# Weight panels, block choice, output chunks and last gates of a hybrid decoder layer in another order

**Trace summary.** How to read it: one execution, slowest core, us unless ns; L and a number is a source line. 1 busy time by engine, 2 the same in 40 slices (tenths; PEclk the granted TensorE clock), 3 DMA queues, 4 the chain that set the end, 5 groups by cost and what they waited for, 6 DMA issues and landing times.

```text
span 1825.0 us, 30917 instructions; the slowest of 8 cores (1815.5 to 1825.0 us)
## 1 busy us (share of the span) xinstructions
PE 1755.5 (96%) x9712; PEld 878.1 (48%) x9712; DVE 1057.5 (58%) x1977; ACT 731.6 (40%) x1571; POOL 238.7 (13%) x456
## 2 busy tenths in 40 slices
PE   6999999999999999999999998999999999999996
PEld 2444544444644444444555544554454555554442
DVE  1135456556555676555667676765566776547345
ACT  1114333344432332252544454435246655543332
POOL 2111111111111111111111101111110110011110
PEclk9999999999999999999999999999999999999998
DMA  9999998999789899999877966978995565459994
GB/s 161 172 168 160 194 166 139 162 190 168 129 137 152 133 167 190 157 190 174 131 130 131 151 112 124 184 137 172 179 153 93 93 106 93 81 111 187 173 177 92
DMA packets 85596, 270.08 MB, mean 148 GB/s; under 512 B 9408, under 2 KB 12480, under 8 KB 85440
## 3 DMA queue, kind: packets, MB, share of 16 engines
q0 software_dynamic: 67056, 234.45, 78.5%
q1 hardware_dynamic: 18384, 33.64, 5.8%
HBM read 485.70 MB, written 16.78 MB: 275 GB/s over the span
## 4 chain that ended last, share of the span: by engine, by line
PE 86%; DMA 5%; DVE 4%; issue 2%; ACT 2%; DVEq 0%; ACTq 0%; POOLq 0%; SPq 0%
PE pb L589 38%; PE scr L589 35%; DMA ring<-wpk 4%; PE pb L720 3%; PE scr L702 2%; PE scr L668 2%; PE pb L747 2%; PE pb L668 1%; PE pb L742 1%; PE scr L641 1%; DMA KT<-spill 1%; PE scr L704 1%; DVE bm L1142 1%; ACT P L897 0%; DVE tb L993 0%
## 5 line engine op out<-in xcount | busy, mean ns | idle before, releaser
L589 PE MATMUL pb<-xb,ring 128*128 128x512 bf16 x2528 | 589.6, 381 | 10.6 <-DMA ring<-wpk 3.8
L589 PE MATMUL scr<-xb,ring 128*128 128x512 bf16 x2144 | 496.5, 383 | 24.9 <-POOL kmT L1301 13.8
L1287 POOL DMA_DIRECT2D ring<-wpk x440 | 232.8, 530 | 1530.2 <-PE pb L589 555.3
L589 PEld LDWEIGHTS pb<-xb,ring 128*128 128x128 bf16 x2528 | 240.9, 98 | 282.2 <-issue 19.4
L589 PEld LDWEIGHTS scr<-xb,ring 128*128 128x128 bf16 x2144 | 207.8, 99 | 272.1 <-issue 40.4
L589 PE MATMUL pb<-hF,ring 128*128 128x512 bf16 x804 | 181.5, 379 | 0.0
L589 PE MATMUL scr<-hF,ring 128*128 128x512 bf16 x796 | 179.1, 379 | 0.9 <-DVE hF L1230 0.9
L847 ACT ACTIVATE tb<-xf 128x512 f32<-128x512 f32 x80 | 50.4, 630 | 235.9 <-DVE xf L1031 201.9
L589 PEld LDWEIGHTS scr<-hF,ring 128*128 128x128 bf16 x796 | 76.7, 98 | 89.4 <-issue 2.8
L589 PEld LDWEIGHTS pb<-hF,ring 128*128 128x128 bf16 x804 | 76.9, 98 | 86.5
L894 ACT ACTIVATE P<-scr,bias 128x256 bf16<-128x256 f32 (+1 forms) x240 | 89.4, 481 | 60.8 <-DVE bias L1164 54.9
(11 more groups left out here) (146 smaller groups left out, 1838.7 us busy)
## 6 DMA issues: line engine op xcount, KB each, us to landing
ring<-wpk POOLq DMA_DIRECT2D x440, 512.0 KB, 9.7
spill<-xf SPq DMA_DIRECT2D x32, 256.0 KB, 10.2
xf<-xT SPq DMA_DIRECT2D x3, 2048.0 KB, 28.7
hF<-spill SPq DMA_DIRECT2D x24, 256.0 KB, 9.7
outT<-xf SPq DMA_DIRECT2D x24, 256.0 KB, 9.8
xb<-xT POOLq DMA_DIRECT2D x3, 1024.0 KB, 14.0
xf<-xT SPq DMA_DIRECT2D x8, 256.0 KB, 8.4
KT<-spill SPq DMA_DIRECT2D x8, 256.0 KB, 8.9
```

Of the source, the lines that this page charges most:

```text
L589: ins = e.matmul(pbk[b][:, :], lhsT=w[:, c0:c0 + 128], rhs=rhs(i), start=(opens and i == 0), stop=(closes and i == last), skip_group_check ...
L1287: e.dma_start(out=ring[slot][:], in_=src).then_inc(*landed("slot%d" % slot, gi))
```

**Old kernel.**

- median of 3 runs: 1824.03 us (1823.46 to 1825.83)
- profiled execution: 1826.5 us; span of its slowest core, which the rows show, 1825.0 us
- spans of the 8 cores: 1815.5 to 1825.0 us
- TensorE (PE) busy: 1755.5 us, 96%
- VectorE (DVE) busy: 1057.5 us, 58%
- ScalarE (ACT) busy: 731.6 us, 40%
- granted TensorE clock, mean: 0.992 of full speed
- queue 0 (panels among its loads): 234.45 MB, 78.5% of 16 engines' span

**Computes.**

```python
x   = layer_norm(ALPHA * x + 0.5 * swiglu(x, ffn1_w_up, ffn1_w_down))
z   = x @ w_in                                   # q, k, v, h, g_b, g_c, gates
# MoBA: each query sees its own block of 256 keys (causal) and the 3 past blocks
# with the highest q . mean(k of the block)
y_attn = moba_attention(q, k, v) @ w_proj_attn   # 8 heads of 128
y_conv = (g_b * short_conv(g_c * h, conv_w, conv_b)) @ w_proj_conv
gate_attn, gate_conv = split(sigmoid(gates + b_gate))
mix = (gate_attn * y_attn + gate_conv * y_conv) @ w_out
x   = layer_norm(ALPHA * x + mix)
x   = layer_norm(ALPHA * x + 0.5 * swiglu(x, ffn2_w_up, ffn2_w_down))
```

**Modification.** Five parts. In tiles 0 to 2 the merge's panels are packed in the order of use, so that two gates share one and two projections share one. Tile 3 gets panels of its own (G3), in its own order of use. The block choice comes after two of the four groups of values, and behind the values ScalarE runs a one-column Tanh (PT), in tiles 1 to 3, which has its function table loaded there. Output chunks 0 and 1 are computed together: k = 0 to 6 of both, then k = 7 of both. The tail's first gate keeps its place; the last product comes before the second gate, not behind it, and the last two pieces are otherwise spread over the same four gates.

```diff
@@ -29,8 +29,8 @@
 
 
 
-STAGES = ("U1", "D1", "K", "Q", "V", "C", "GP", "W", "U2", "D2")
-STAGE_BLOCKS = {"U1": 352, "D1": 176, "K": 64, "Q": 64, "V": 64, "C": 192, "GP": 256, "W": 64, "U2": 352, "D2": 176}
+STAGES = ("U1", "D1", "K", "Q", "V", "C", "GP", "W", "U2", "D2", "G3")
+STAGE_BLOCKS = {"G3": 256, "U1": 352, "D1": 176, "K": 64, "Q": 64, "V": 64, "C": 192, "GP": 256, "W": 64, "U2": 352, "D2": 176}
 STAGE_PANEL0 = {}
 _n = 0
 for _s in STAGES:
@@ -44,7 +44,7 @@
     if _c + 1 < 8:
         GP_ORDER += [("GA", _c + 1, 0), ("GA", _c + 1, 1)]
     GP_ORDER += [("PP", _c, 0), ("PP", _c, 1)]
-GP_POS = {(k, c, u): 4 * c + 2 * u + (k == "PP") for (k, c, u) in GP_ORDER}
+GP_POS = {k: i for i, k in enumerate(GP_ORDER)}
 
 
 def gp_side(u, ahead):
@@ -55,6 +55,9 @@
         if c + ahead < 8:
             out.append(("GA", 3, c + ahead, u))
     return out
+
+
+G3_POS = {k: i for i, k in enumerate(gp_side(1, 1) + gp_side(0, 4))}
 
 
 def blocks_of(unit):
@@ -74,6 +77,9 @@
     if kind == "C":
         _, t, c, p = unit
         return "C", range((3 * c + p) * 8, (3 * c + p) * 8 + 8)
+    if kind in ("GA", "PP") and unit[1] == 3:
+        g = G3_POS[unit]
+        return "G3", range(g * 8, g * 8 + 8)
     if kind in ("GA", "PP"):
         g = GP_POS[kind, unit[2], unit[3]]
         return "GP", range(g * 8, g * 8 + 8)
...
@@ -348,21 +356,19 @@
     out += with_norm([("U", 1, 1, j, u) for j in range(8) for u in range(2)], 0, 0, 3, 1, False)
     for t in range(NT):
         kqv = [("K", t, h) for h in range(NH)] + [("Q", t, h) for h in range(NH)]
-        kqv += [("V", t, i, sp) for i in range(4) for sp in range(2)]
-        if t >= 2:
-            kqv.append(("GS", t))
+        kqv += [("V", t, i, sp) for i in range(2) for sp in range(2)] + ([("GS", t)] if t >= 2 else [])
+        kqv += [("V", t, i, sp) for i in range(2, 4) for sp in range(2)]
         if t > 0:
             kqv = with_norm(kqv, t - 1, 1, 3, 2)
         else:
             for c in range(8):
                 kqv.insert(9 + 2 * c, ("LF", 0, 0, c))
-        out += kqv
+        out += kqv + ([("PT", t)] if t > 0 else [])
         rows, last = stage_rows(t)
         out += [("X", t)] + rows + [("X", None)]
         gp = [(k, t, c, u) for (k, c, u) in GP_ORDER] if t < 3 else gp_side(0, 4)
-        tail = []
-        for x in last:
-            tail += x + [gp.pop(0)]
+        tail = last[0] + gp[0:1] + last[1] + last[2] + gp[1:3] + last[3] + gp[3:4]
+        gp = gp[4:]
         if t < 3:
             gp = with_norm(gp, t + 1, 0, 0, 2)
         out += tail + gp
@@ -778,11 +784,25 @@
                 unit = ("W", t, n)
                 b, before = any_bank(unit, ("resid", "W", t, 0, n))
                 open_bank(before)
-
-                def first(k):
-                    if n == 0:
-                        e.wait_ge(*at("mrg", t, k))
-                group(unit, b, lambda k: merged(t, k), first)
+                group(unit, b, lambda k: merged(t, k))
+
+            def out_proj_pair(t):
+                for n in range(2):
+                    b, before = any_bank(("W", t, n), ("resid", "W", t, 0, n))
+                    open_bank(before)
+                for ks in (range(0, 7), range(7, 8)):
+                    for n in range(2):
+                        unit = ("W", t, n)
+                        for k in ks:
+                            gi, w, c0 = weight(unit, k)
+                            if n == 0:
+                                e.wait_ge(*at("mrg", t, k))
+                            ins = e.matmul(pbk[bank_of[unit]][:, :], lhsT=w[:, c0:c0 + 128], rhs=merged(t, k), start=(k == 0), stop=(k == 7),
+                                           skip_group_check=True)
+                        if 7 in ks:
+                            ins.then_inc(*sig("mm", *unit))
+                            if n == 1:
+                                panel_freed[gi] = ("mm",) + unit
 
             e.wait_ge(*at("setup", "ones"))
             for x in PLAN:
@@ -817,7 +837,9 @@
                     gate(*x[1:])
                 elif kind == "PP":
                     project(*x[1:])
-                elif kind == "W":
+                elif kind == "W" and x[2] == 0:
+                    out_proj_pair(x[1])
+                elif kind == "W" and x[2] > 1:
                     out_proj(*x[1:])
 
         @block.scalar
@@ -962,6 +984,8 @@
                     square("W", x[1], 0, x[2])
                 elif kind == "PL":
                     e.activation(out=epst[:, 1:2], in_=epst[:, 0:1], func=AF.Ln).then_inc(*sig("lntab"))
+                elif kind == "PT":
+                    e.activation(out=epst[:, 1:2], in_=epst[:, 0:1], func=AF.Tanh).then_inc(*sig("lntab"))
                 elif kind == "LM":
                     norm_scale(*x[1:])
                 elif kind == "LX" and x[2] < 2:
```

More of the change, by code:

```diff
@@ L122, in pack_weights @@
         for u in range(2):
+            W = inp["w_proj_attn" if u == 0 else "w_proj_conv"][0]
             group("GP", 8 * GP_POS["GA", c, u], w_in, 6144 + 1024 * u + c * 128, 8)
-            W = inp["w_proj_attn" if u == 0 else "w_proj_conv"][0]
             group("GP", 8 * GP_POS["PP", c, u], W, c * 128, 8)
+            group("G3", 8 * G3_POS["GA", 3, c, u], w_in, 6144 + 1024 * u + c * 128, 8)
+            group("G3", 8 * G3_POS["PP", 3, c, u], W, c * 128, 8)
     return out.reshape(-1)
```

**Estimate beforehand.** TensorE, busy 96% of the span, was taken as the bound, so only its 69.5 us idle could go. Terms -6.0 - 1.2 - 4.3 - 0.7 + 2.3 = -9.9 us took 1824.0 to about 1814 us, range 1810 to 1819.

**After the run.** Change in run time: -0.3%.

The changed kernel takes 1820.13 us (median) against 1826.09 us for the kernel before in the same series. Seven of the 18 executions of the kernel before and two of the 18 of the changed kernel were in a slower state (1873 us or more), which the ratios of this document leave out; without them the medians are 1823.66 and 1819.60 us. The ratio is 0.997, 95% interval 0.9963 to 0.9977, so 5.5 us are gained, or 4.2 to 6.8 by the interval. The forecast was 1814 us, in a range of 1810 to 1819. The profiled execution took 1819.05 us; the spans of its cores are 1810.9 to 1817.5 us (before 1815.5 to 1825.0).

What follows compares the result with a forecast made beforehand.

Steps and rivals of the forecast that it cites:

- The tail: Last product waits for ScalarE's copy: 1.4 us added in tile 3, 0.9 in tile 2, 2.3 together; tiles 0 and 1 nothing much.
- The panels: Merges of tiles 0 to 2: packing in order of use frees buffers sooner, taking 6.0 us of ring waits away.
- limited by transfer rate: Opposing case: ring waits return in output or key stage, tile 3's gain is lost; about 1825 us (within 0.2%: 0.07).
- Tile 3's start: Tile 3's first rows: earlier block choice and table load start exponentials about 3 us earlier; four waits fall, 4.3 us away.
- Tile 2's start: Start of tile 2's rows: with the block choice earlier, one wait of 0.7 us falls.
- The output pair: Output chunks 0 and 1: four waits of 0.3 us for the last merged chunk hide under the second group, 1.2 us away.

**Why the prediction was wrong.**

The main cause of the measured outcome: the change gains about what was forecast with the panels' order, the start of tile 3 and the output chunks, and gives about half of it back in the tail, where one gate less now stands between the last transposes and the last product. With the old dealing of the last gates alone put back, the kernel took 1813.02 us, ratio 0.9941 to the kernel before; with all of the change 1820.13 us, ratio 0.997. The difference of the ratios, 0.29%, is 5.3 us. By stretches of TensorE's timeline the tail costs 6.3 us on the mean core: 1.10, 1.73 and 1.16 us in the merges of tiles 0 to 2 and 2.27 us at the end of tile 3.

- **The tail was the step that failed.** The prediction charged 2.3 us, 1.4 for tile 3 and 0.9 for tile 2, and said that tiles 0 and 1 "lose nothing much" as they have one set of transposes; the tail cost 6.3 us, 2.8 us of it in tiles 0 and 1. The second of the two gates behind their one set was what covered VectorE's copy of it. In the changed kernel's tile 1 the transposes end at 775.00 us, the copy starts at 777.60 us, behind 2.9 us of residual and statistics work on VectorE, and TensorE waits 1.70 us; in tile 0 it waits 0.92 us. The trace of the kernel before already had that delay (transposes done at 777.23 us, copy at 779.83), hidden under two gates of 1.73 us. The prediction priced ScalarE's copies in tiles 2 and 3, and left out the place of VectorE's copy in its engine's queue. The Trainium skill, in "TensorE: Matmul & The Clock Gate", section "Architectural detail: the array is 16× 32×32, not 1× 128×128", says that ScalarE and VectorE work strictly first in, first out; the trace agrees, as VectorE's copy is behind 2.9 us of earlier entries though its input is ready. In tiles 2 and 3 the waits came as forecast, 0.82 and 1.39 us, but the stretches grew by 1.16 and 2.27 us (see below).
- **The panels held, in mechanism and about in size.** Forecast 6.0 us, read from the slowest core, whose ring waits in the merges were 6.1 us; the eight cores' mean was 3.4 us (2.1 to 6.1). With the old panel order alone put back the merges took 4.8 us more on the mean core, and the kernel 1825.34 us, ratio 1.0011, that is 0.41% or 7.5 us above the ratio of the change. The 6.0 lies between the two. The mechanism shows in the loads: a panel that held a gate and its later projection kept its buffer, and in tile 0's merge no load was issued for 12.8 us; in order of use the longest pause is 7.0 us. That the loads would be limited by transfer rate instead, the way in which the forecast could have failed, did not come: with panels in order of use no core had a ring wait in any merge, with or without the tail's pause, although a panel's time from issue to landing still grows from 9.1 to 13.1 us within tile 0's merge. Tile 3's own panels were not taken back alone; before the change no core has a ring wait behind tile 2's merge, so nothing shows a gain from them.
- **Tile 3's start held, with a term that was not seen.** Forecast 4.3 us from four waits of TensorE, all to vanish as the first exponentials start about 3 us earlier. They start 2.4 us earlier. Three waits went wholly (2.13 us) and the fourth fell from 2.16 to 1.03 us, not to nothing, so the waits gave 3.3 us. Most of the rest of the 5.2 us in the first eight rows is the granted clock, which falls to half behind these waits on all eight cores of the kernel before and on none of the changed kernel: the eight matmuls behind them took 3.57 us before and 1.89 us after. So not only idle time went, as the prediction had held; it quoted these matmuls for the wait ahead of them, not for their duration. With the block choice alone put back the kernel took 1824.08 us, with the Tanh alone taken out 1821.72 us.
- **Tile 2's start was forecast as 0.7 us gained and lost 0.2 us.** The choice ahead of the last values put VectorE's copies of those values behind the choice, and on the slowest core the first scores of tiles 2 and 3 wait for them 1.7 us in all, against 0.2 us before. With the choice alone put back tile 2's start was 0.2 us shorter again.
- **The output pair held:** forecast 1.2 us in four tiles, measured 0.46 us in each of tiles 0 to 2, 1.4 us. No run took this part back alone; the waits for the last merged chunk are gone, and the stretch is as much shorter in every run that keeps the part.

The sum therefore misses by the tail: 6.3 us in the place of 2.3. With the tail left as it was the kernel stands at 0.9941, 10.8 us below the kernel before; the forecast without its tail term was 12.2 us.

Why tile 3's end pays 2.27 us for a recorded wait of 1.39 us can be read from the traces of the changed kernel and of the one with the old tail. At the interruption 0.16 us of overlap is lost (last section). Both kernels have another wait of 2.62 us ahead of it; behind that the clock falls to half on all eight cores of the changed kernel, but with the old tail on six, and the two others are 1.7 us faster up to the norm sums, which is 0.4 us of the mean. The norm sums at the end of the stretch wait 1.21 us for VectorE in the mean, and 0.83 us with the old tail, another 0.4 us. With the 1.39 us this is about 2.3 us. Tile 2's 1.16 us likewise are 0.98 us on seven cores and 2.40 us on one where the clock fell. Not settled is why the clock falls on some cores only behind the same wait.

**What to carry to other kernels.**

Work between a producer and its consumer on TensorE covers the whole way through the other engine: before moving it, read the time at which the copy between them starts, not only how long it takes. A wait of TensorE is worth more than its own length when the matmuls behind it run at half clock, so read their duration too. Buffers that are freed late are helped by packing weights in the order of use, and a gain of that kind is lost again if another part of the same change puts a pause into the same stretch.

**What the runs showed of the hardware.**

- Waits with a few short matmuls between them were followed by a stretch at half the granted clock. With the block choice put back, TensorE was busy for 1.57 us of a window of 3.5 us; the clock fell within it (0.83 in its mean) and stood at 0.50, 1.2 GHz, in the next 3 us, where eight 512-wide matmuls took 3.57 us instead of 1.89. The changed kernel, with a wait of 1.03 us in the same place, stays at 1.00. The Trainium skill, in "TensorE: Matmul & The Clock Gate", section "What's actually happening", names these two levels, 1.2 and 2.4 GHz; the rows agree.
- The same wait is not followed by the same clock everywhere: a wait of 2.62 us near tile 3's end stands on all eight cores of all six profiled executions, and the clock fell at it on 42 of these 48 cores.
- A recorded wait is a little less than what it costs. The wait for the last merged chunk was 0.29 us, and without it the stretch was 0.46 us shorter in each of three tiles. A row of eight matmuls lasts 1.89 us, but the next row starts 1.73 us after it when nothing waits: the 0.16 us of overlap is lost at each interruption, and 0.29 + 0.16 = 0.45 us.
- The eight cores run the same program, yet their ring waits in the merges differ threefold (2.1 to 6.1 us before), so a term read from the slowest core alone is not that of the others.
